# The last 256 tokens of an output projection with tokens stationary and weights moving, and another order in the opening

## The chip, the core and the metric

The kernel runs on one core of a Trainium2 chip. The metric is the device time of one execution in microseconds, taken as the median of several runs. Beside it stands the span of a profiled execution: the time from its first to its last instruction. The core has TensorE (PE; its weight loads are listed as PEld), VectorE (DVE), ScalarE (ACT), GpSimd (POOL), SyncE (SP, which here only issues DMAs), and 16 DMA engines. TensorE's clock has two levels, 1.2 and 2.4 GHz; the profile gives the granted one as a share of the higher.

## What is computed

One step of a one-layer hybrid decoder, for 512 prompt tokens and 8 sample tokens (520 together, model width 1024). Latent attention and a state-space mixer read the same normalised input; what matters here is the beginning and the end:

```python
def _rmsnorm(x, w):
    y = xf * lax.rsqrt(jnp.mean(xf * xf, axis=-1, keepdims=True) + EPS)
    return (y * w.astype(jnp.float32)).astype(x.dtype)

def _in_projection(x, lw):
    h = _rmsnorm(x, lw['norm_pre'])
    return jnp.split(h @ lw['w_in'], SPLIT_POINTS, axis=-1)

def _merge(x, o_attn, y_ssm, lw):
    mix = jnp.concatenate([o_attn, y_ssm], axis=-1)
    return x + _rmsnorm(mix @ lw['w_out'], lw['norm_post'])
```

`mix` is 520 x 2048, `w_out` 2048 x 1024.

## The kernel before

Everything lies transposed, features on the 128 partitions and tokens along the row (TT = 520, two halves of 260). A product of two float32 matrices is made of three float32r matmuls (`three`, lines 1755 to 1759): each operand is split into a rounded high half and the rest, and low x high, high x low and high x high are added in PSUM. ScalarE makes the high half (`hi`, L641), VectorE the low one (`lo`, L1077).

The program has no planner. Each engine has its own list of instructions, written out by hand, and they meet at semaphores. The weights come as ITEMS, one tile of 128 x 1024 each (0.5 MB): 40 for the projections into the layer, then 32 for the output projection (items 40 to 71; NIN = 40). SP loads item i once the low half of item i-4 is made (`load_item`), ScalarE rounds it when TensorE has used item i-4 (`hi(i+3)` in the step of item i), VectorE follows with `lo(i+3)`, and TensorE waits for it (`v_wlo`). There are four slots.

The opening. SP issues the eight tiles of x and, after tiles 1, 3 and 5, pieces 1 to 3 of the first two weight tiles; piece 0 is issued by ScalarE (L771) behind the small table `cols`. TensorE first runs six dummy products on zeros (L1962, plain float32, 256 columns), then `first_two`: the first two weight tiles piece by piece, as x and weights arrive (L1808, L1812, L1816). ScalarE rounds x and weights (L778, L783), then squares x (L647); GpSimd adds the eight squares (L1661); in the middle of item 3 TensorE adds them over partitions with a matrix of ones (`norm_total(0)`, L1842), and ScalarE makes the root `r_pre` from that (`root(0, r_pre)`, L685 and L675), which stands in its step of item 1, ahead of `hi(4)` in the step of item 2. VectorE needs `r_pre` to scale what item 0 to 2 gave (L1269) and for every output from item 3 on (L1104).

The output projection. For a half of the tokens h and a tile of 128 output features m there are 48 matmuls: 16 tiles of the 2048 inputs, three products each; the weights are stationary, 260 tokens move. An item holds 8 of the 16, so 24 matmuls. After each m ScalarE squares the sum (L669) and copies it, times `norm_post`, to `outp` (L670); GpSimd adds the squares (L1730). `out_norm_total(h)` adds them over the partitions (L1848, L1850), ScalarE makes the root (L679, L675). For the first half VectorE and GpSimd multiply by the root, add x (L1606, L1611, L1739, L1741) and SP stores, all beside the second half's matmuls. For the second half this is the end of the program: VectorE multiplies (`finish_last`, L1600), TensorE adds x for m = 0 to 3 with identity matmuls (L2189, L2192), which ScalarE copies out (L1057), VectorE adds x for m = 4 to 7 (L1634, L1635), and SP stores in four pieces (L619).

Meanwhile, during the first items of this stage, VectorE still updates the sample tokens' states (L1416, L1424), and SP loads broadcasts for that (`load_bcs`), reloads x (`xres_g`, `xres_u`) and stores the states (L517).

## Time and profile before

| | us |
|---|---|
| median of 3 runs | 506.93 (506.39 to 507.68) |
| profiled execution, its own time | 506.42 |
| its span | 504.6 |
| TensorE busy | 493.4 (98%) |
| VectorE busy | 345.6 (68%) |
| ScalarE busy | 293.4 (58%) |
| GpSimd busy | 86.2 (17%) |
| DMA | 105.72 MB, 210 GB/s in the mean |

Busy times are sums of records over the span. Matmuls are pipelined, so their records overlap: the rhythm of a stream is the distance of two starts, not the length of a record. In a timeline a line gives start, duration, engine, source line, operation, output and inputs with shapes, and how many instructions it merges; brackets say how long the engine was idle before and who released it. Weight loads, matmuls and engines other than SP are timed from their own records; for a DMA the line shows only its issue.

### The profile page before, as it was taken

The numbers are of one execution on the slowest core, as the hardware profiler recorded it, in microseconds if no ns is written. First come the engines' busy times: TensorE is split into PE (matmuls) and PEld (weight loads), VectorE is DVE, ScalarE is ACT, GpSimd is POOL, SyncE is SP. The second block draws the span as 40 slices with busy tenths as digits, with TensorE's granted clock in tenths as the row PEclk, the third lists the DMA queues.
The fourth block names the chain that finished last, engine by engine and source line by source line (L and its number), as shares of the span: only waits on it lengthen the run. The fifth ranks groups of instructions, "written<-read, shape, count | busy, mean of one in ns | idle before, by whom it ended". The sixth has DMA issues, their size and how long they took to land.

```text
span 504.6 us, 12857 instructions
## 1 busy us (share of the span) xinstructions
PE 493.4 (98%) x5002; PEld 440.3 (87%) x5002; DVE 345.6 (68%) x758; ACT 293.4 (58%) x616; POOL 86.2 (17%) x104
## 2 busy tenths in 40 slices
PE   8999999999999999999999999999999999999996
PEld 7999999999999998999999775666666699999994
DVE  5543768693856566644523698799997899996642
ACT  6543412234376473664616985689996879674532
POOL 1631000020010010000000132244554302110520
PEclk9999999999999999999999999999999999999999
DMA  8534223469898998989886542737435777889712
GB/s 307 197 128 150 81 65 103 132 212 357 280 332 281 308 294 286 326 278 332 298 279 185 60 130 49 255 92 123 142 95 184 229 251 230 296 270 376 242 58 84
DMA packets 58975, 105.72 MB, mean 210 GB/s; under 512 B 7722, under 2 KB 27859, under 8 KB 58787
## 3 DMA queue, kind: packets, MB, share of 16 engines
q1 hardware_dynamic: 58482, 104.59, 65.3%
q8 instruction: 40, 0.66, 0.5%
q10 hardware_dynamic: 432, 0.31, 0.2%
q14 instruction: 21, 0.16, 0.1%
HBM read 95.62 MB, written 7.76 MB: 205 GB/s over the span
## 4 chain that ended last, share of the span: by engine, by line
PE 80%; DVE 9%; ACT 6%; issue 3%; DMA 1%; SPq 0%; POOL 0%; DVEq 0%; ACTq 0%; POOLq 0%
PE pm L1757 17%; PE pm L1758 16%; PE pm L1759 16%; PE px L1868 3%; PE px L2056 3%; PE pm L2043 3%; PE px L1893 3%; PE pm L2075 3%; DVE w_lo L1077 2%; DVE u L1170 1%; PE px L2019 1%; PE pm L2022 1%; PE pm L2067 1%; ACT w_hi L641 1%; PE px L2058 1%
## 5 line engine op out<-in xcount | busy, mean ns | idle before, releaser
L1757 PE MATMUL pm<-xw_hi,w_lo 128*128 128x260 f32 x520 | 150.7, 290 | 0.9 <-DVE w_lo L1077 0.9
L1758 PE MATMUL pm<-xw_lo,w_hi 128*128 128x260 f32 x520 | 147.1, 283 | 0.0
L1759 PE MATMUL pm<-xw_hi,w_hi 128*128 128x260 f32 x520 | 146.9, 283 | 0.0
L641 ACT ACTIVATE w_hi<-w_raw 128x1024 fp32r<-128x1024 f32 (+1 forms) x70 | 72.4, 1037 | 73.2 <-PE pm L1759 61.0
L1077 DVE TENSOR_TENSOR w_lo<-w_raw,w_hi 128x1024 fp32r<-128x1024 f32 (+1 forms) x70 | 86.6, 1242 | 38.0 <-ACT w_hi L641 37.8
L1757 PEld LDWEIGHTS pm<-xw_hi,w_lo 128*128 128x128 f32 x520 | 98.0, 188 | 2.7 <-DVE w_lo L1077 1.1
L1758 PEld LDWEIGHTS pm<-xw_lo,w_hi 128*128 128x128 f32 x520 | 97.9, 188 | 0.1
L1759 PEld LDWEIGHTS pm<-xw_hi,w_hi 128*128 128x128 f32 x520 | 97.9, 188 | 0.0
L1757 PE MATMUL pm<-mix_hi,w_lo 128*128 128x260 f32 x224 | 63.8, 285 | 0.1
L1759 PE MATMUL pm<-mix_hi,w_hi 128*128 128x260 f32 x224 | 63.3, 283 | 0.0
L1757 PEld LDWEIGHTS pm<-mix_hi,w_lo 128*128 128x128 f32 x224 | 42.2, 188 | 0.6 <-DVE mixlo_a L1469 0.3
L1759 PEld LDWEIGHTS pm<-mix_hi,w_hi 128*128 128x128 f32 x224 | 42.2, 188 | 0.0
L761 ACT ACTIVATE alpha<-nmh 128x1 f32<-128x1 f32 x16 | 4.7, 295 | 56.1 <-DVE nmh L1183 56.1
L1170 DVE SCALAR_TENSOR_TENSOR u<-xbc,cols,u 128x511 f32<-128x511 f32 (+2 forms) x36 | 27.0, 750 | 7.0 <-ACT u L704 6.1
L1758 PE MATMUL pm<-mixlo_s,w_hi 128*128 128x260 f32 x112 | 31.7, 283 | 0.0
L1758 PE MATMUL pm<-mixlo_a,w_hi 128*128 128x260 f32 x112 | 31.6, 283 | 0.0
L1104 DVE TENSOR_TENSOR z<-pm,r_pre 128x260 f32<-128x260 f32 x32 | 13.5, 426 | 25.0 <-PE pm L1759 24.9
L1678 POOL TENSOR_TENSOR xdte<-xdt,toend 128x512 f32<-128x512 f32 x8 | 9.8, 1231 | 110.5 <-DVE xdt L1378 110.5
L1670 POOL COPY xlast<-xbc 128x11 f32<-128x11 f32 x12 | 6.0, 502 | 132.4 <-DVE xbc L1104 132.4
L1688 POOL TENSOR_SCALAR pr<-pr,rsum 128x128 f32<-128x128 f32 (+3 forms) x32 | 19.4, 606 | 49.4 <-DVE rsum L1457 48.7
L2056 PE MATMUL px<-kn,q 128*128 128x128 f32 (+3 forms) x64 | 23.1, 443 | 0.8 <-ACT pr L917 0.8
L1416 DVE SCALAR_TENSOR_TENSOR hring<-bcs,dxs,hring 128x128 f32<-128x128 f32 x64 | 23.1, 422 | 0.0
(314 smaller groups left out, 1081.9 us busy)
## 6 DMA issues: line engine op xcount, KB each, us to landing
page<-in_cache SPq DMA_DIRECT2D x128, 288.0 KB, 4.2
w_raw<-in_w_in SPq DMA_DIRECT2D x32, 512.0 KB, 5.5
w_raw<-in_w_out SPq DMA_DIRECT2D x32, 512.0 KB, 4.7
dec<-ac_dram SPq DMA_DIRECT2D x16, 256.0 KB, 10.0
hring<-in_ssm_state SPq DMA_DIRECT2D x8, 512.0 KB, 8.2
o_ssms<-hring SPq DMA_DIRECT2D x8, 512.0 KB, 6.7
w_raw<-in_w_qb SPq DMA_DIRECT2D x6, 384.0 KB, 2.9
xraw<-in_xT SPq DMA_DIRECT2D x8, 260.0 KB, 4.8
```

Source lines behind the costliest of these rows:

```text
L641: act.activation(w_hi[s][:, 0:n], w_raw[s][:, 0:n], ACT.Copy).then_inc(a_whi, 1)
L1077: dve.tensor_tensor(w_lo[s][:, 0:n], w_raw[s][:, 0:n], w_hi[s][:, 0:n].bitcast(F), ALU.subtract)\
L1170: last = dve.scalar_tensor_tensor(b[:, s:NT], xbc[:, t, 0:NT - s], col(C_CW + 4 * t + 3 - s), b[:, s:NT], ALU.mult, ALU.add)
L1416: dve.scalar_tensor_tensor(hring[b][:, t, :], bcs[b % 2][:, g, :], dxs[:, 0, t, b:b + 1], hring[b][:, t, :], ALU.mult, ALU.add).then_inc(v ...
L1688: pool.tensor_scalar(x, x, rsum[:, k:k + 1], 0.0, ALU.mult, ALU.add).then_inc(g_n, 1)
L1757: pe.matmul(out, wl, xh, start=start, stop=False)
L1758: pe.matmul(out, wh, xl, start=False, stop=False)
L1759: return pe.matmul(out, wh, xh, start=False, stop=stop)
L1868: last = pe.matmul(px[32 * j:32 * j + 32, n % 2, 64 * half:64 * half + 64], w, pages[s][:, j, c:c + 64], start=op == 0, stop=op == 4)
L1893: last = pe.matmul(px[32 * j:32 * j + 32, 3, 0:KVR], ptb[:, n % 2, c:c + 32], pages[page_slot(2 * n + half)][:, j, 0:KVR], start=half == 0 ...
L2043: last = pe.matmul(out, w_uk[:, h % 2, r, :], ckv[:, r, 0:NT], start=r == 0, stop=r == 1)
L2056: pe.matmul(px[:, n % 3, 0:w], q[:, h, P * b:P * b + P], kn[:, h % 2, 0:w], start=True, stop=False)
```

## The change

The second half of the tokens becomes the last 256 (two tiles of 128), the first half grows to 264 (FW). For the last 256 the roles change: 128 tokens are the stationary operand (high and low halves of `mix`), the weights move, 512 output features at a time, from a new layout of the same matrix (`w_tok`). The output then has tokens on the partitions and features along the row. So the sum of squares is ScalarE's own running sum (`accum_out`), one value per token, and there is no matmul with ones, no GpSimd addition, no identity matmul. `norm_post` is needed as a row on all partitions (`wrow`, loaded as a broadcast), and x as `xtok`, token by token. The first of the two halves of the features is squared before the end, and its mean enters the root as a bias. The last four items stay in their slots and are used twice, first for token tile 0, then for tile 1.

In the opening, piece 0 of the first two weight tiles is issued by SP behind x tile 0, there are five dummy products, and the first root stands one step later in ScalarE's list, behind `hi(4)`.

```diff
-         + [("out", h, m, k) for h, ms in enumerate(((range(4), (4,), (5,), (6,), (7,)), (range(6), (6,), (7,))))
-            for run in ms for k in range(2) for m in run])
+         + [("out", m, 0, k) for run in (range(4), (4,), (5,), (6,), (7,)) for k in range(2) for m in run]
+         + [("tok", f, k, k // 7) for ks in (range(4), range(4, 8)) for f in range(2) for k in ks])
+FW = TT - 2 * P
+TOK_BANKS = [[6, 0], [7, 1]]
...
         for k in range(KD):
             sp.dma_start(xraw[:, k, :], a["xT"][:, k, :]).then_inc(s_x[k], 16)
+            if k == 0:
+                for i in range(2):
+                    sp.dma_start(w_raw[i][:, 0:256], a["w_in"][i][:, 0:256]).then_inc(s_w0[0], 16)
...
             load_item(i)
+            if i == NIN + 16:
+                sp.dma_start(wrow, a["w_row"].partition_broadcast(P)).then_inc(s_pt, 16)
+            if i in (NIN + 17, NIN + 19):
+                t = (i - NIN - 17) // 2
+                sp.dma_start(xtok[:, t], a["x_tok"][:, t]).then_inc(s_pt, 16)
...
-                sp.dma_start(xres_g[:, k], a["xT"][:, k]).then_inc(s_xr, 16)
+                sp.dma_start(xres_g[:, k], a["xT"][:, k, 0:FW]).then_inc(s_xr, 16)
...
+        for t in range(2):
+            for f in range(2):
+                sp.wait_ge(v_fin, SHARE + 2 * t + f + 1)
+                c = slice(512 * f, 512 * f + 512)
+                sp.dma_start(a["o_yt"][:, t, c], outt[:, t, c]).then_inc(s_out, 16)
...
+        def tok_square(t, f):
+            n = 2 * f + t
+            act.wait_ge(p_acc, UNIT0[NIN + NOUT] + n + 1)
+            if n == 0:
+                act.wait_ge(p_ss, 7)
+            act.activation(sq[n % 2][:, 0:512], tok_bank(t, f), ACT.Square, accum_out=ss[:, 2 * t + f:2 * t + f + 1]).then_inc(a_sq, 1)
+
+        def tok_root(t):
+            act.wait_ge(a_sq, SQ0[6] + 3 + t)
+            act.wait_ge(v_tok, 4)
+            act.activation(r_tok[:, t:t + 1], ss[:, 2 * t + 1:2 * t + 2], ACT.Ln, bias=mean[:, t:t + 1], scale=1.0 / D).then_inc(a_rt, 1)
+            inverse(r_tok[:, t:t + 1], 9 + t)
...
         act.dma_start(cols, a["cols"]).then_inc(s_cols, 16)
-        for i in range(2):
-            act.dma_start(w_raw[i][:, 0:256], a["w_in"][i][:, 0:256]).then_inc(s_w0[0], 16)
...
-            if i == 1:
+            if i == 2:
                 root(0, r_pre)
...
+            if i == NIN + NOUT + 11:
+                tok_square(0, 0)
+                tok_square(1, 0)
...
-        out_root(1)
-        for m in range(SUMMED):
-            act.wait_ge(p_acc, UNIT0[-1] + m + 1)
-            act.activation(outp[:, m, halves[1]], sum_bank(m), ACT.Copy).then_inc(a_out, 1)
+        for t in range(2):
+            tok_square(t, 1)
+            tok_root(t)
...
+        def tok_weight(t, f):
+            c = slice(512 * f, 512 * f + 512)
+            dve.wait_ge(a_sq, SQ0[6] + 2 * f + t + 1)
+            dve.tensor_tensor(outt[:, t, c], tok_bank(t, f), wrow[:, c], ALU.mult).then_inc(v_tok, 1)
+
+        def tok_finish(t, f):
+            c = slice(512 * f, 512 * f + 512)
+            dve.scalar_tensor_tensor(outt[:, t, c], outt[:, t, c], r_tok[:, t:t + 1], xtok[:, t, c], ALU.mult, ALU.add)\
+               .then_inc(v_fin, 1)
...
+        dve.wait_ge(s_pt, 64)
+        tok_weight(0, 0)
+        tok_weight(1, 0)
+        for t in range(2):
+            dve.tensor_scalar(mean[:, t:t + 1], ss[:, 2 * t:2 * t + 1], 1.0 / D, EPS, ALU.mult, ALU.add).then_inc(v_tok, 1)
+        for t in range(2):
+            tok_weight(t, 1)
+            dve.wait_ge(v_tok, 5 + t)
+            dve.wait_ge(a_inv, 9 + t)
+            tok_finish(t, 0)
+            tok_finish(t, 1)
...
-        for _ in range(6):
+        for _ in range(5):
             none = qlp[:, 0].rearrange("p b n -> p (b n)")[:, 0:256]
...
+        def tok_product(i, t, j):
+            s, (_, f, kk, _) = slot(i), ITEMS[i]
+            k, c, ts = 2 * kk + j, slice(512 * j, 512 * j + 512), slice(FW + P * t, FW + P * t + P)
+            return three(tok_bank(t, f), (mixlo_a, mixlo_s)[k // 8][:, k % 8, ts], mix_hi[:, k, ts], w_lo[s][:, c], w_hi[s][:, c],
+                         k == 0, k == 15)
+
+        for i in range(NIN + NOUT, NIN + NOUT + 12):
+            pe.wait_ge(v_wlo, i + 1)
...
+        for t in range(2):
+            for i in range(NIN + NOUT + 12, len(ITEMS)):
+                pe.wait_ge(v_wlo, i + 1)
+                for j in range(2):
+                    last = tok_product(i, t, j)
+            last.then_inc(p_acc, 1)
```

## Rows read from the trace of the kernel before

**Rows 1.** Windows: stretch, length, busy PE, PEld, DVE, ACT, POOL, clock, DMA share, GB/s
```profile
403.00:449.00 46.00, 45.95 (x381) 45.61 (x381) 45.04 (x126) 36.80 (x78) 5.76 (x6) 1.00 0.79 256
```

**Rows 2.** Timeline, TensorE, item 71: its first and 24th matmul
```profile
491.88 0.28 PE L1757 MATMUL pm<-mix_hi,w_lo 128*128 128x260 f32 x1
...
494.63 0.28 PE L1759 MATMUL pm<-mix_hi,w_hi 128*128 128x260 f32 x1
```

**Rows 3.** Timeline of the ending, and the window of the last stores
```profile
494.95 0.39 ACT L669 ACTIVATE sq<-pm 128x260 f32<-128x260 f32 x1 [4.99 <-PE pm L1759]
...
497.10 2.46 DVE L1600 TENSOR_TENSOR outp<-outp,r_pre 128x520 f32<-128x520 f32 x3 [10.66 <-ACT r_pre L675]
...
500.48 0.42 DVE L1635 TENSOR_TENSOR outp<-outp,xres_u 128x260 f32<-128x260 f32 x1
...
501.30 0.52 SPq L619 DMA_DIRECT2D o_y<-outp  x1
...
500.30:503.50 3.20, 0.00 (x0) 0.00 (x0) 0.60 (x2) 0.00 (x0) 0.00 (x0) 1.00 0.95 324
```

**Rows 4.** Timeline of the opening
```profile
1.61 5.31 PE L1962 MATMUL px<-qlp 128*128 128x256 f32 x12 [1.61 <-POOL qlp L1642]
...
5.79 0.72 ACT L783 ACTIVATE w_hi<-w_raw 128x256 fp32r<-128x256 f32 x2 [1.12 <-DMA w_raw<-in_w_in]
...
6.47 0.45 PE L1962 MATMUL px<-qlp 128*128 128x256 f32 x1
...
6.54 0.86 PE L1808 MATMUL pm<-xw_hi,w_hi 128*128 128x260 f32 x4
```

**Rows 5.** Timeline from GpSimd's last square to item 4
```profile
25.32 1.30 POOL L1661 TENSOR_TENSOR sqs<-sqs,sqb 128x520 f32<-128x520 f32 x1
...
27.29 1.04 PE L1842 MATMUL px<-sqs,cm 128*128 128x260 f32 x4
...
27.93 0.92 ACT L685 ACTIVATE r_pre<-px,epsc 128x260 f32<-128x260 f32 x2 [8.09 <-PE px L1842]
...
30.45 1.23 DVE L1077 TENSOR_TENSOR w_lo<-w_raw,w_hi 128x1024 fp32r<-128x1024 f32 x1 [5.78 <-ACT w_hi L641]
...
30.57 0.28 PE L1759 MATMUL pm<-xw_hi,w_hi 128*128 128x260 f32 x1
31.73 0.39 PE L1757 MATMUL pm<-xw_hi,w_lo 128*128 128x260 f32 x1 [0.88 <-DVE w_lo L1077]
```

**Rows 6.** Timeline, TensorE, value projection: matmuls of 512 columns
```profile
282.80 0.40 PE L1759 MATMUL pm<-uv_hi,ck_hi 128*128 128x512 f32 x1
...
284.85 0.39 PE L1759 MATMUL pm<-uv_hi,ck_hi 128*128 128x512 f32 x1
```

**Rows 7.** ScalarE's timeline with a sum, then groups by form: busy us, mean ns
```profile
317.41 0.69 ACT L917 ACTIVATE pr<-px,nmx 128x512 f32<-128x512 f32 x1 [0.90 <-DVE nmx L1451]
317.99 0.19 ACT L917 ACTIVATION_READ_ACCUMULATOR pr<-px,nmx 128x1 f32 x1
...
L755 ACT ACTIVATE nmx<-nmx 128x1 f32<-128x1 f32 x2 | 0.6, 280 | 0.0
...
L1465 DVE TENSOR_TENSOR u<-pm,z 128x512 f32<-128x512 f32 x8 | 5.5, 682 | 0.0
...
L1170 DVE SCALAR_TENSOR_TENSOR u<-xbc,cols,u 128x510 f32<-128x510 f32 x12 | 9.0, 750 | 0.4
```

**Rows 8.** Output projection: w_lo, a window, a wait; and the page's broadcasts
```profile
442.82 2.90 DVE L1077 TENSOR_TENSOR w_lo<-w_raw,w_hi 128x1024 fp32r<-128x1024 f32 x2
...
450.00:454.00 4.00, 4.00 (x35) 4.00 (x34) 4.00 (x14) 1.97 (x3) 0.00 (x0) 1.00 1.01 316
...
458.12 1.06 ACT L641 ACTIVATE w_hi<-w_raw 128x1024 fp32r<-128x1024 f32 x1 [3.29 <-DMA w_raw<-in_w_out]
...
dec<-ac_dram SPq DMA_DIRECT2D x16, 256.0 KB, 10.0
```

More of the change, by code:

```diff
@@ L49 @@
     UNIT0.append(_u)
-    _u += {"in": 2, "qb": 4, "out": _it[3] if _it[0] == "out" else 0}[_it[0]]
+    _u += 2 if _it[0] == "in" else 4 if _it[0] == "qb" else _it[3] * (2 if _it[0] == "tok" else 1)
 UNIT0.append(_u)
 NIN_UNITS = UNIT0[NIN]
-BANKS = [[0, 1, 2, 3, 0, 1, 2, 3], [0, 1, 2, 3, 6, 7, 0, 1]]
-HALVES = [sum(it[0] == "out" and it[3] == 0 for it in ITEMS[:i + 1]) for i in range(len(ITEMS))]
+FW = TT - 2 * P
+TOK_BANKS = [[6, 0], [7, 1]]
+HALVES = [sum(it[0] in ("out", "tok") and it[3] == 0 for it in ITEMS[:i + 1]) for i in range(len(ITEMS))]
 NSTEP = NPAGE
@@ L71 @@
 T_E0, T_E1 = range(2)
[L74 removed]
+NORM_TILES = [8, 3, 2, 4, 4, 8]
 NORM_WIDTH = [D, QR, KVR, 512, 512, D]
@@ L612, in _ @@
         for m in (0, 1, 5, 2, 3, 6, 4, 7):
[L613 to L619 removed]
+            store_out(m)
+        for t in range(2):
[3 more added lines that the diff above has]
+                sp.dma_start(a["o_yt"][:, t, c], outt[:, t, c]).then_inc(s_out, 16)
         sp.wait_ge(s_ssm, 16)
@@ L1627, in _ @@
             if 0 <= done < SHARE:
-                finish(0, done)
-                residual(0, done)
-        dve.wait_ge(a_inv, 9)
-        for n in range(len(LAST)):
-            finish_last(n)
-        dve.wait_ge(v_scaled, SHARE + len(LAST))
-        dve.tensor_tensor(outp[:, 4:7, halves[1]], outp[:, 4:7, halves[1]], xres_g[:, 4:7, halves[1]], ALU.add).then_inc(v_fin, 1)
-        dve.tensor_tensor(outp[:, 7, halves[1]], outp[:, 7, halves[1]], xres_u[:, halves[1]], ALU.add).then_inc(v_fin, 1)
+                finish(done)
+                residual(done)
+        dve.wait_ge(s_pt, 64)
[9 more added lines that the diff above has]
+            tok_finish(t, 1)
     @block.gpsimd
@@ L1745, in _ @@
             if i % 2 and 1 <= m <= 6:
-                out_add(0, m - 1)
+                out_add(m - 1)
         for m in range(SHARE, 8):
-            out_finish(0, m)
-        for j in range(6):
-            out_add(1, j)
+            out_finish(m)
     @block.tensor
@@ L2148, in _ @@
         group_sum(1)
-        for i in range(NIN, len(ITEMS)):
-            s, (_, h, m, k2) = slot(i), ITEMS[i]
-            n = 8 * h + m
+        for i in range(NIN, NIN + NOUT):
+            s, (_, m, _, k2) = slot(i), ITEMS[i]
             pe.wait_ge(v_wlo, i + 1)
             if k2 == 0:
-                if n >= 14:
-                    pe.wait_ge(a_out, n - 5)
-                elif n in (12, 13):
+                if m >= 4:
+                    pe.wait_ge(a_out, m - 3)
+                elif m == 0:
@@ L2170, in _ @@
             xl = (mixlo_a, mixlo_s)[k2]
             for k in range(8):
-                if n == 0:
+                if m == 0:
                     pe.wait_ge((v_mla, v_mls)[k2], k + 1)
                 c = slice(P * k, P * k + P)
-                last = three(out_bank(h, m), w_lo[s][:, c], w_hi[s][:, c], xl[:, k, halves[h]],
-                             mix_hi[:, 8 * k2 + k, halves[h]], k2 == 0 and k == 0, k2 == 1 and k == 7)
+                last = three(out_bank(m), w_lo[s][:, c], w_hi[s][:, c], xl[:, k, 0:FW],
+                             mix_hi[:, 8 * k2 + k, 0:FW], k2 == 0 and k == 0, k2 == 1 and k == 7)
@@ L2177, in _ @@
             last.then_inc(p_acc if k2 == 1 else p_half, 1)
+        def tok_product(i, t, j):
[5 more added lines that the diff above has]
+            pe.wait_ge(v_wlo, i + 1)
+            if i == NIN + NOUT:
+                pe.wait_ge(v_y, 8)
+            if i == NIN + NOUT + 4:
+                pe.wait_ge(a_out, 6)
+            if i == NIN + NOUT + 8:
+                pe.wait_ge(v_mls, 9)
+            for j in range(2):
+                for t in range(2):
+                    last = tok_product(i, t, j)
+                    if ITEMS[i][3] and j == 1:
+                        last.then_inc(p_acc, 1)
+            if not ITEMS[i][3]:
+                last.then_inc(p_half, 1)
@@ L2182, in _ @@
             if i == NIN + NOUT + 4:
-                out_norm_total(0)
-        out_norm_total(1)
-        pe.wait_ge(s_xr, 128)
-        pe.wait_ge(a_out, 14)
-        for m in range(SUMMED):
-            pe.matmul(sum_bank(m), cm[:, M_ID, :], xres_g[:, m, halves[1]], start=True, stop=False)
-        for m in range(SUMMED):
-            pe.wait_ge(v_scaled, SHARE + m // 2 + 1)
-            pe.matmul(sum_bank(m), cm[:, M_ID, :], outp[:, m, halves[1]], start=False, stop=True).then_inc(p_acc, 1)
+                out_norm_total()
+        for t in range(2):
+            for i in range(NIN + NOUT + 12, len(ITEMS)):
+                pe.wait_ge(v_wlo, i + 1)
+                for j in range(2):
+                    last = tok_product(i, t, j)
+            last.then_inc(p_acc, 1)
     return ctx
```

151 lines of the change are left out of this document (67 added, 84 removed).

## The prediction

> **What bounds the kernel now.** I read the page first: TensorE is busy 98% of a span of 504.6 us, so nearly everything that shortens the span must shorten TensorE's own stream or the two ends where it has no full stream. Then the windows by stage, the timelines of the opening and of the ending, and the releasers of idle times. They show three places that the change touches.
>
> The output projection is one unbroken stream of 768 matmuls of 260 columns; in 403 to 449 us TensorE is busy 45.95 of 46 us [rows 1]. Its rhythm is read between two starts, since records overlap: item 71, the last, starts a matmul at 491.88 and its 24th at 494.63, so 23 steps take 2.75 us, 0.1196 us each [rows 2]. VectorE is busy 45.04 of the same 46 us [rows 1]: it prepares the low halves of the weights only just in time.
>
> After the last matmul (its record ends at 494.91 [rows 2]) comes 9.7 us in which TensorE has little to do: total of squares, root, scaling, the identity matmuls that add x, the last stores. The chain runs from ScalarE's square at 494.95 through three VectorE products (497.10 to 499.56) and two sums to 500.90; the last store is issued at 501.30, and the DMA engines are full until about 503.5 [rows 3].
>
> In the opening TensorE runs six dummy products until 6.92 us, 12 records of 0.43 to 0.45 us, the last from 6.47; the first real product starts behind them, at 6.54 by its record, and four of them are through by 7.40, 0.12 us each from 6.92. The first weights only land at 5.79 [rows 4]. Later there is one real stall: a product starts at 30.57 and the next, due at 30.69, at 31.73, 1.04 us late, and its record of 0.39 in place of 0.28 loses 0.1 more: 1.14 us. The cause is an order on ScalarE: it waits for the squares' total (8.09 us idle), computes the root, and only then rounds weights 4; VectorE's w_lo follows at 30.45, and TensorE waits for that [rows 5].
>
> **Part 1, the projection's matmuls.** Removed: the 384 matmuls of 260 columns for the second half of the tokens. Added: 192 of 512 (16 k tiles, 3 products, 2 token tiles, 2 feature halves). The first half grows from 260 to 264 columns, so the sum of columns is equal, 199,680 in both. What changes is the number. The same three-product pattern with 512 moving columns runs in the value projection: from 282.80 to 284.85 are nine steps, 0.2278 us each [rows 6]. With 0.1196 at 260 that is a slope of 0.00043 us per column and some 0.008 us that each matmul costs besides; at 264 columns 0.1213. Before: 768 x 0.1196 = 91.85. After: 384 x 0.1213 + 192 x 0.2278 = 46.58 + 43.74 = 90.32. Gain 1.5 us, all on the path. Starts are given to 0.01 us, which over nine steps is 0.001 each and 0.2 on the 192: bounds 1.2 and 1.8. That a new PSUM bank comes every three matmuls costs nothing by these rows: in the opening the bank changes at every product and the step is 0.12 as well [rows 4].
> The Trainium skill, TensorE: Matmul & The Clock Gate, section Back-to-back issue gap, gives about 131 ns per matmul at 512 columns for a stream of weight load and matmul, and N/2.4 + 2.5 ns for the isolated gap. By the first the 192 would take 25 us and the gain would be 20 us; this trace has 228 ns in just such a stream and speaks against it. By the second the gain would be 192 x 2.5 = 0.5 us.
>
> Per item still one tile of 1024 weight columns comes in, and costs ScalarE and VectorE what it did; an item of 12 matmuls takes 2.73 us in place of 2.87, against about 1.2 us of VectorE for its w_lo. The last four items are passed twice, once for each token tile. Item 71's rounding now queues behind two squares (0.77 each) on ScalarE: these begin about 0.5 us before item 67 ends, so the high half is ready some 2.1 us and the low half 3.4 us after it, and TensorE wants it after 18 matmuls, 4.1 us. Cover 0.7 us.
>
> **Part 2, the ending.** The first token tile ends under the second's 24 matmuls (5.5 us); what is left is the second one. From the end E of the last matmul: ScalarE's square of 512 with its sum, 0.75 (317.41 to 318.18 for the exponential of that size and its sum [rows 7]) to E+0.8; logarithm and exponential on one column, 0.28 each [rows 7], to E+1.4; beside them VectorE's product from PSUM, 0.68 [rows 7], E+0.85 to E+1.5; then two scalar_tensor_tensor of 512 at 0.75 [rows 7], which overlap by 0.1, to E+2.3 and E+3.0. Before, the same point is 500.90, E+6.0 [rows 3]: 3.0 us less. The POOL additions, the ones and identity matmuls, and four copies are gone with it. The stores: before, 1.07 MB in four issues (130 KB a feature tile) fill the engines from 500.3 to 503.5, at 324 GB/s in the mean [rows 3], and the span ends 1.1 us later. After, only 2 x 256 KB are left at the end: issued at E+2.35 and E+3.05, moving 0.85 later (499.45 to 500.3 before), at that rate 0.81 each, the last one until E+4.7, then the same 1.1, or less: E+5.7 against E+9.7. Gain 4.0 us; bounds 3.0 (chain alone) and 4.4.
> New waits: VectorE's wait for the loads of wrow and xtok stands behind its last w_lo and nothing else; the loads are issued 50 us before. Its waits for the roots hold only the finishing sums.
>
> **Part 3, what is added beside the stream.** wrow and two xtok loads, 1.5 MB, are issued at items 56, 57 and 59, near 435 to 445 us; the x reload before them shrinks by 1.05 MB, but that was earlier (406 to 428). There the DMA engines are full: share 1.01 at 316 GB/s in 450 to 454, and a weight load kept ScalarE waiting 3.29 us at 458.12 [rows 8]. 1.5 MB are 4.7 us at that rate; the mean share up to 449 is 0.79 [rows 1], so of the 16 us from 434 to 450 some 3 are free for it. The rest delays the loads behind it by some 2 us. The cover: the w_lo pair at 442.82 is of items 55 and 56 and ends at 445.72 [rows 8]; item 56 starts 15 items of 2.87 and 1.1 us of extra products before 491.88 [rows 2], at 447.7, 2.0 us later. Such covers are thin because VectorE is late, not the loads: between a load's landing and its w_lo lie its rounding and VectorE's queue, so a later landing is partly taken up there. I take 0 and keep 2 us for the range. The three issues themselves, 0.4 us each, cost nothing: SP's queue waits for each w_lo before each weight load.
>
> **Part 4, the opening.** One of six dummies less: 0.86 us. The first weights move from ScalarE's queue to SP's, behind the first x tile only; the bytes ahead of them are 0.58 MB and no longer shared, so they land near 5 us, before the dummies end at 6.06. The seven x tiles behind are issued 0.9 us later, but each landing is set by the bytes ahead of it, which from tile 2 on are the same, so they land when they did, within 0.3. The dummies run at 0.43 us a record of 256 columns in two passes, the 1.2 GHz level, and the real ones at 0.12, the 2.4 GHz level; the rise lies between 6.47 and 6.92 [rows 4]. If it stays there, the real products from 6.06 on run at half rate until then and give back 0.2 to 0.4. Net 0.55, bounds 0 and 0.86. The Trainium skill, same page, section The HAM clock gate, says that the window which lifts the clock runs freely and does not start with the kernel; by that rule the rise stays or scatters, which agrees with counting only part of the 0.86.
> A second limit: the ones matmul at 27.29 needs POOL's sum of squares, ready at 26.62 [rows 5]; TensorE can come 0.6 us earlier there and no more, and 0.55 fits.
> The root moved behind weights 4: ScalarE rounds them at about 20 to 21, VectorE follows at 25, and the 1.14 us stall goes. Next late is r_pre: the root itself still follows the total; VectorE's three products, first outputs and w_lo 5 then end near 33, and TensorE, 5.75 us per item of 48, wants item 5 at 35.9. Gain 1.14 (bounds 0.8 and 1.15). Opening: 1.7 us. TensorE's stream follows without slack, so it carries to the end.
>
> **Sum.** 1.7 + 1.5 + 4.0 = 7.2 us off the profiled execution's 506.42 (span 504.6) gives 499.2; the median of the runs shown is 506.93, 0.5 above the profiled one: 499.7.
>
> **Rivals.**
> (a) The opening's dummy gives nothing, because the clock or POOL holds TensorE: 0.5 less, 500.3. For it: POOL's 0.6 us. Against: the stall's 1.14 does not hang on it. 0.11.
> (b) DMA in the output stage: a weight load or the state broadcast behind it (bcs 7, issued after the new loads) comes late enough to stop TensorE by 1 to 2.5 us: 501.3. For it: DMA share 1.0, VectorE's 98%. Against: the covers of part 3. 0.2.
> (c) With activations as the stationary operand and a bank change every three, a 512-column matmul takes 0.233 us in place of 0.2278: then halving the number saves 0.5 in place of 1.5, 500.7. The steady steps [rows 6] and the opening's bank changes speak against it. 0.05. (The skill's isolated gap comes to the same 0.5.)
> (d) Slower: the broadcast of wrow is not one of bandwidth. The page has 10.0 us to landing for a 256 KB broadcast of dec [rows 8]; if a 512 KB one held the queue for 20 us, at SP's place behind item 56, the loads would starve. It decides from 7.2 us of gain plus about 1.5 of cover, a delay of 8.7 us; at 18 us of delay the time is 506.9 + 9.3 = 516. Against it: it has 128 runs of 4 KB where dec has four of 512 bytes for each of its 128 rows. 0.04.
> (e) The change does less than it says: the last stores and the opening keep their times (the ending gains only the chain's 3.0, and the stall at 31 is replaced by one for r_pre, 1.1 lost): gain 3.0 + 1.5 + 0.6, 501.8. 0.08.
> (f) A wait that no row shows takes 5 us or more back: 505 to 508, within 0.3%. 0.05.
> The forecast holds 0.47.
>
> **Chances.** A measurement here can tell about 0.3%, 1.5 us, from no change. The forecast, (a), (b), (c) and (e) are faster by more: 0.91. Within 0.3% is (f), 0.05, slower is (d), 0.04. Range 498.6 to 502.4: the forecast with its bounds, (a), (c), (e) and most of (b).
>
> **What would show it.** Right: tok matmuls 0.228 apart, 264-column ones 0.121; TensorE's first real product near 6.1; no gap near 30; about 5.7 us from the last matmul to the end. Wrong: waits of TensorE for w_lo between 440 and 475, a lower granted clock beyond 7 us, a wait at the ones matmul near 27, or a last store that lands over 3 us after its issue.

## The result and the profile after

The changed kernel takes 502.25 us (median of 4 runs, 501.54 to 503.04) against 507.12 of before beside it (4 runs): ratio 0.991, 95% interval 0.9897 to 0.9922. It is faster, by about 4.9 us in place of the 7.2 forecast; 499.7 was forecast, with a range up to 502.4, so the median lies at the range's far end. The profiled execution takes 501.84 with a span of 500.0, against 506.42 and 504.6.

The page's head, of the changed kernel: busy time and share of the span of each engine.

```profile
span 500.0 us, 12403 instructions
PE 486.9 (97%) x4788; PEld 426.5 (85%) x4788; DVE 347.2 (69%) x763; ACT 289.8 (58%) x606; POOL 82.4 (16%) x98
```

Three marks on TensorE's stream divide the 4.6 us between the spans: the first product of item 4 (the expectations below call it the second; it is the one that stalled at 31.73 [rows 5]), the first product of the output projection, and E, the end of the last weight product.

| profiled execution | before | changed | gained |
|---|---|---|---|
| item 4, first product | 31.73 | 31.39 | 0.3 |
| output projection starts | 400.61 | 400.98 | -0.4 |
| from there to E | 94.30 | 93.13 | 1.2 |
| E to the end | 9.7 | 5.9 | 3.8 |

So the ending and the projection came nearly as forecast (4.0 and 1.5), and the opening's 1.7 us is gone: already at item 4 only 0.3 is there, and at 401 us TensorE is late.

The ending, timeline of the changed kernel (start, duration, engine, line, operation, in brackets the idle time before it and its releaser); it answers to [rows 3]:

```profile
493.71 0.40 PE L1789 MATMUL pm<-w_hi,mix_hi 128*128 128x512 f32 x1
494.14 0.60 ACT L686 ACTIVATE sq<-pm 128x512 f32<-128x512 f32 x1 [4.31 <-PE pm L1789]
494.64 0.20 ACT L686 ACTIVATION_READ_ACCUMULATOR sq<-pm 128x1 f32 x1
494.86 0.69 DVE L1622 TENSOR_TENSOR outt<-pm,wrow 128x512 f32<-128x512 f32 x1 [3.42 <-ACT sq L686]
494.87 0.29 ACT L692 ACTIVATE rsum<-nmx 128x1 f32<-128x1 f32 x1
495.19 0.20 ACT L698 ACTIVATE rsum<-rsum 128x1 f32<-128x1 f32 x1
495.59 1.42 DVE L1627 SCALAR_TENSOR_TENSOR outt<-outt,rsum,xtok 128x512 f32<-128x512 f32 x2
496.37 1.00 SPq L630 DMA_DIRECT2D o_yt<-outt  x2
```

From E = 494.11 the sums end at 497.01, E+2.9 (forecast E+3.0), and the span at 500.03, E+5.9 (forecast E+5.7).

The projection, same view: where the 264-column products end and the 512-column ones start, and the last of them after 489 us. It answers to [rows 2] and [rows 6].

```profile
447.79 0.28 PE L1789 MATMUL pm<-mix_hi,w_hi 128*128 128x264 f32 x1
447.91 0.28 PE L1787 MATMUL pm<-mix_hi,w_lo 128*128 128x264 f32 x1
448.03 0.28 PE L1788 MATMUL pm<-mixlo_s,w_hi 128*128 128x264 f32 x1
448.14 0.29 PE L1789 MATMUL pm<-mix_hi,w_hi 128*128 128x264 f32 x1
448.27 0.40 PE L1787 MATMUL px<-w_hi,mixlo_a 128*128 128x512 f32 x1
...
489.08 0.39 PE L1787 MATMUL pm<-w_hi,mixlo_s 128*128 128x512 f32 x1
...
493.01 0.39 PE L1789 MATMUL pm<-w_hi,mix_hi 128*128 128x512 f32 x1
```

From 489.08 to 493.01 are 17 steps, 0.231 us each; over all 187 undisturbed steps of that kind the mean is 0.2321, and 0.1213 at 264 columns (380 steps). No wait for w_lo is among them. The windows of the stretch (length, busy PE, PEld, DVE, ACT, POOL, clock, DMA share, GB/s; against [rows 8]) show full DMA engines, and a TensorE that never stops:

```profile
448.00:456.00 8.00, 8.00 (x38) 6.53 (x37) 7.86 (x31) 4.26 (x9) 0.00 (x0) 1.00 1.02 385
456.00:470.00 14.00, 14.00 (x63) 11.45 (x62) 8.60 (x13) 7.48 (x11) 3.89 (x4) 1.00 1.02 403
```

The opening, timelines of GpSimd, VectorE and TensorE, against [rows 5]:

```profile
20.55 7.22 POOL L1694 TENSOR_TENSOR sqs<-sqs,sqb 128x520 f32<-128x520 f32 x4
...
23.96 1.22 DVE L1100 TENSOR_TENSOR w_lo<-w_raw,w_hi 128x1024 fp32r<-128x1024 f32 x1
...
24.24 2.11 POOL L1694 TENSOR_TENSOR sqs<-sqs,sqb 128x520 f32<-128x520 f32 x1
...
26.50 1.28 POOL L1694 TENSOR_TENSOR sqs<-sqs,sqb 128x520 f32<-128x520 f32 x1
...
26.55 0.28 PE L1789 MATMUL pm<-xw_hi,w_hi 128*128 128x260 f32 x1
27.92 1.11 PE L1872 MATMUL px<-sqs,cm 128*128 128x260 f32 x4 [1.09 <-POOL sqs L1694]
28.68 0.47 PE L1787 MATMUL pm<-xw_hi,w_lo 128*128 128x260 f32 x1
...
31.39 0.28 PE L1787 MATMUL pm<-xw_hi,w_lo 128*128 128x260 f32 x1
```

The stall at item 4 is gone (its products follow each other), but a new one of 1.09 us stands before the ones matmul. TensorE comes there 0.6 us earlier than before, and GpSimd's last addition ends 1.16 us later, at 27.78 in place of 26.62. The addition that ran beside w_lo 4, which the change moved there, took 2.11 us instead of 1.30.

Two smaller losses follow in this execution. At 110 us TensorE waits 0.52 us for queries that VectorE makes (0.30 in before), after VectorE had waited 0.32 us for a DMA at 100.92; that costs 0.22 us. At 120 us TensorE waits for a page of the cache, which costs 0.6.

```profile
119.55 0.29 PE L1898 MATMUL px<-page,qr 128*32 128x64 f32 x8
120.23 0.65 PE L1898 MATMUL px<-page,qlp 128*32 128x64 f32 x32 [0.38 <-DMA page<-in_cache]
```

### The profile page after: what moved, and what is told of

Its sections match the earlier page's. It is cut to its first block, busy times and chain, and to the rows that moved or that the text cites. A ratio compares the mean times of both kernels' runs of the same rounds, so it can differ in the third digit from the quotient of the medians.

```text
span 500.0 us, 12403 instructions
## 1 busy us (share of the span) xinstructions
PE 486.9 (97%) x4788; PEld 426.5 (85%) x4788; DVE 347.2 (69%) x763; ACT 289.8 (58%) x606; POOL 82.4 (16%) x98
## 4 chain that ended last, share of the span: by engine, by line
PE 75%; DVE 7%; ACT 6%; issue 3%; SPq 3%; DMA 3%; POOL 2%; DVEq 0%; ACTq 0%; POOLq 0%
PE pm L1787 15%; PE pm L1788 15%; PE pm L1789 15%; PE pm L2105 3%; PE px L2086 3%; PE px L1898 3%; PE pm L2073 3%; PE px L1923 3%; POOL sqs L1694 2%; DVE u L1193 1%; PE px L1788 1%; PE px L1789 1%; PE px L1787 1%; PE px L2049 1%; PE pm L2052 1%
## 5 line engine op out<-in xcount | busy, mean ns | idle before, releaser
L1787 PE MATMUL pm<-mix_hi,w_lo 128*128 128x264 f32 x128 | 36.9, 288 | 0.0
L1789 PE MATMUL pm<-mix_hi,w_hi 128*128 128x264 f32 x128 | 36.3, 283 | 0.0
L1787 PEld LDWEIGHTS pm<-mix_hi,w_lo 128*128 128x128 f32 x128 | 24.1, 188 | 0.5 <-issue 0.2
L1789 PEld LDWEIGHTS pm<-mix_hi,w_hi 128*128 128x128 f32 x128 | 24.1, 188 | 0.0
L2105 PE MATMUL pm<-pt,v 128*128 128x512 f32 (+3 forms) x64 | 22.4, 448 | 0.6 <-DVE u L1488 0.6
L1447 DVE CUSTOM_DVE_ANT_0 prod<-hring,bcs 128x128 f32<-128x128 f32 x64 | 22.2, 401 | 0.4
```

Source lines behind the costliest of these rows:

```text
L1447: dve.tensor_tensor_reduce(prod[:, t % 4, :], hring[b][:, t, :], bcs[b % 2][:, 2 + g, :], 1.0, 0.0, ALU.mult, ALU.add, ys[:, t, b:b + 1]). ...
L1787: pe.matmul(out, wl, xh, start=start, stop=False)
L1789: return pe.matmul(out, wh, xh, start=False, stop=stop)
L2105: pe.matmul(pm[:, 3, P * kb:NT], v[:, kb, VH * h:VH * h + VH], pt[:, toff(kb):toff(kb) + NT - P * kb], start=kb == 0, stop=kb == 3).then_i ...
```

## Experiments

Each kernel is the changed one with the edit shown, unless it says otherwise. Marks are of its profiled execution; ratios are to before, measured beside it. Before has 31.73, 400.61, and E at 494.91. The runs were made on several chips: the median of before beside them was 507.12 us for the changed kernel, the opening of before, the root of before, the page earlier and the ones matmul later; 506.40 for the opening alone, w_lo 4 held and the weights on ScalarE's queue; 506.68 for the last three and the same again. Medians are comparable within such a group; many of the intervals overlap, and then the argument rests on the marks.

| kernel | median us | ratio, 95% | item 4 | projection starts | E |
|---|---|---|---|---|---|
| changed | 502.25 | 0.9897 to 0.9922 | 31.39 | 400.98 | 494.11 |
| the same again | 501.22 | 0.9876 to 0.9908 | 31.83 | 400.39 | 493.52 |
| opening of before | 501.76 | 0.9884 to 0.9917 | 31.79 | 400.54 | 493.69 |
| opening alone | 506.39 | 0.9989 to 1.0007 | 32.06 | 400.78 | 495.11 |
| root of before | 501.68 | 0.9887 to 0.9924 | 31.64 | 400.32 | 493.45 |
| page earlier | 501.49 | 0.9880 to 0.9929 | 31.77 | 400.63 | 493.75 |
| ones matmul later | 500.46 | 0.9865 to 0.9918 | 30.83 | 399.38 | 492.51 |
| w_lo 4 held | 500.23 | 0.9863 to 0.9901 | 31.24 | 399.53 | 492.68 |
| later, weights on ScalarE's queue | 500.48 | 0.9869 to 0.9904 | 30.36 | 399.58 | 492.72 |
| all three | 499.64 | 0.9845 to 0.9881 | 30.34 | 398.59 | 491.73 |
| all three, six dummies | 499.64 | 0.9852 to 0.9915 | 30.36 | 398.69 | 491.83 |
| later and held | 500.57 | 0.9866 to 0.9905 | 30.20 | 398.43 | 491.57 |

### Is the opening's gain hidden later, or did it never arise?

The opening of before in the changed kernel:

```
-                for i in range(2):
-                    sp.dma_start(w_raw[i][:, 0:256], ...)   # behind the first x tile
+        for i in range(2):
+            act.dma_start(w_raw[i][:, 0:256], ...)
-            if i == 2:
+            if i == 1:
                 root(0, r_pre)
-        for _ in range(5):
+        for _ in range(6):
```

> The changed kernel with the whole opening of the kernel before: six dummy products, first weights on ScalarE's queue, root ahead of weights 4. Only the projection and the ending are new. Theory 1 (a lead is absorbed): in the changed kernel TensorE is 0.44 us ahead of before at 32 us, 0.24 ahead at 111 us, and 0.37 behind from 120 us on, because VectorE meets the turned queries at 100.92 (a DMA) and TensorE meets the second page at 120.23 (a DMA). Then the opening is worth nothing at the end: this kernel takes 501.9 to 502.7 us, 0.990 to 0.992 of before, the same as the changed one. Theory 2 (the forecast's: TensorE's stream follows without slack): the opening is worth its 0.45 us or more at the end; this kernel takes 502.7 if it is what the trace shows at 32 us, and 503.9 if it is the 1.7 of the forecast.

Measured: 501.76, the same as the changed kernel within either interval, with item 4 at 31.79 and the projection's start at 400.54. The opening is worth nothing. Its own marks are those of before, so what follows them is the new projection and ending alone: E is 1.2 us earlier, and the end another 3.8.

The reverse, the kernel before with nothing but the new opening:

> The kernel before with nothing new but the opening (five dummies, first weights on SyncE's queue, root behind weights 4). Two theories of where the forecast's 1.7 us went. Theory 1 (it never arose): the later x tiles and GpSimd's slower addition take it back within the first 32 us; item 4's second product starts 0.34 us earlier to 0.05 later than in before (31.4 to 31.8), and the time is within 0.4 us of before: ratio 0.999 to 1.000. Theory 2 (it arises and is hidden by the new output stage): then here it shows, 1.7 us off before, ratio 0.9966.

Measured: ratio 0.9998 (0.9989 to 1.0007). No difference. As a net gain it never arose: item 4 comes at 32.06, 0.3 us later than in before, behind a wait of 1.32 us.

```profile
21.21 7.24 POOL L1662 TENSOR_TENSOR sqs<-sqs,sqb 128x520 f32<-128x520 f32 x4
...
26.99 0.28 PE L1760 MATMUL pm<-xw_hi,w_hi 128*128 128x260 f32 x1
28.59 1.11 PE L1843 MATMUL px<-sqs,cm 128*128 128x260 f32 x4 [1.32 <-POOL sqs L1662]
```

Over the five executions that have the new opening unaltered (changed, again, page earlier, operands exchanged below, opening alone) the projection starts at 400.98, 400.39, 400.63, 400.26 and 400.78, in the mean 400.61: the figure of before's one execution. The scatter is 0.7 us.

### What took the stall's 1.14 us back?

The root alone put back:

```
-            if i == 2:
+            if i == 1:
                 root(0, r_pre)
```

> The changed kernel with the root back ahead of weights 4 (five dummies and SyncE's queue stay). Theory 1: moving the root only exchanged the stall at item 4 (1.14 us) for a longer one at the ones matmul, since VectorE's w_lo 4, free of the root, now runs beside one of GpSimd's additions and that takes 2.11 us instead of 1.30. So here all GpSimd additions after the second are 1.30, the ones matmul comes near 27.2, the stall before item 4 is back, and item 4's second product starts near 32.1, 0.6 to 0.7 later than in the changed kernel; the end differs by less than that, 502.2 to 502.9. Theory 2: the move is worth its 1.14 us wherever it lies: item 4 near 32.6 and the end at 503.4.

Measured: as the first theory has it where the mechanism is concerned. No addition of GpSimd but the fourth is slow, the ones matmul starts at 27.13 without a wait, and the stall before item 4 is back (30.48 to 31.64). But item 4 is not 0.6 later than in the changed kernel; 31.64 lies amid the 31.39 to 32.06 of the new order. The two stalls are worth the same, and the time shows no difference.

VectorE's w_lo 4 held until the additions are done:

```
+            if i == 2:
+                dve.wait_ge(g_sq, 7)
             if 4 <= i + 2 < NIN:
                 lo(i + 2)
```

> The changed kernel, but VectorE's w_lo of weights 4 also waits for GpSimd's seventh addition of squares. Theory 1 (the two engines get in each other's way): all GpSimd additions but the fourth (beside w_lo 3) are 1.30 us, the sum is ready 0.8 us earlier, near 27.0 to 27.6, the wait at the ones matmul shrinks from 1.1 to 1.5 us to 0.3 to 0.8, and item 4 starts 0.8 us earlier against GpSimd's first addition; w_lo 4 ends near 28.6, well before TensorE wants it. Since TensorE's lead carried to the end with the ones matmul met later, the time falls by 0.8 against the 501.7 of the opening's other forms: 500.9. Theory 2 (the slow addition is a matter of the addition, not of its neighbour): it stays at 2.1 us and nothing moves.

Measured: 500.23, ratio 0.9863 to 0.9901. By ratio this overlaps the changed kernel's; its E, 492.68, is 0.7 to 1.4 us earlier than in the four executions with the new ending and the new opening unaltered (493.41 to 494.11). GpSimd's last four additions take 6.43 us in place of 7.22 to 7.24, the wait is 0.54, item 4 comes at 31.24 although the squares began 0.6 us later than in the changed kernel's execution.

```profile
21.20 6.43 POOL L1696 TENSOR_TENSOR sqs<-sqs,sqb 128x520 f32<-128x520 f32 x4
...
27.66 1.23 DVE L1100 TENSOR_TENSOR w_lo<-w_raw,w_hi 128x1024 fp32r<-128x1024 f32 x1 [3.22 <-POOL sqs L1696]
...
27.77 1.12 PE L1874 MATMUL px<-sqs,cm 128*128 128x260 f32 x4 [0.54 <-POOL sqs L1696]
```

The slow addition is thus the neighbour's doing: 0.8 us for one w_lo beside it. The same 2.11 us was in the trace of before, in the fourth addition, which runs beside w_lo 3, and no step of the prediction had looked at it. VectorE's and GpSimd's timelines of before:

```profile
19.87 1.24 DVE L1077 TENSOR_TENSOR w_lo<-w_raw,w_hi 128x1024 fp32r<-128x1024 f32 x1 [0.97 <-ACT w_hi L641]
...
20.17 2.11 POOL L1661 TENSOR_TENSOR sqs<-sqs,sqb 128x520 f32<-128x520 f32 x1
```

The Trainium skill, SBUF — State Buffer, section Who interferes with whom, says that a VectorE instruction with two SBUF inputs contends with a GpSimd instruction that reads SBUF, and calls the port pair that they share an exclusive lock; w_lo is such an instruction, and by that rule the stretched addition could have been foreseen. The traces agree: the stretched addition is 0.79 to 0.86 us longer in every one of them. They also show that the two take turns. In all 21 such pairs, over 14 executions, w_lo ends 1.08 to 1.13 us after the end of the addition before, however early it started (it lasts from 1.22 to 2.36 us), and the stretched addition ends 1.15 to 1.18 us after w_lo.

TensorE meets the total later:

```
-                    if (i, r, k) == (3, 1, 0):
+                    if (i, r, k) == (3, 1, 3):
                         norm_total(0)
```

> The changed kernel, but TensorE meets the ones matmul of the first squares' total three groups of three matmuls later in item 3 (1.07 us of other products ahead of it). Theory 1: GpSimd's sum ends at 27.8 whatever TensorE does, so the wait of 1.09 us at the ones matmul shrinks to under 0.1, the root comes no later, and item 4 starts 1.0 us earlier (30.3 to 30.5 in place of 31.39). What of it is left at the end tells of slack: 501.2 if TensorE's lead carries through, 502.2 if the meetings with DMAs between 100 and 120 us absorb it. Theory 2 (forecast's reading): the next limit is the root for the first outputs; then TensorE waits for r_pre at item 4 or 5 and the time is unchanged, with a wait of 1 us near 33 to 36.

Measured: 500.46. The wait is 0.31, item 4 comes at 30.83, and no wait for r_pre follows. TensorE's lead over before is 0.90 us at item 4, 1.2 at the projection's start, and nothing of it is lost to the end. So my own theory of absorption fell here: a lead does carry through. What the prediction says of TensorE's stream, that it follows without slack, holds, but for single meetings with a DMA such as those at 110 and 120 us. The medians (500.46 against 501.49 to 501.76 for the three neighbours on this chip) go the same way, though the intervals overlap.

### Is the page's wait part of the change?

```
+            if i == 17:
+                load_pages(0)
             for n in steps(i + 1):
-                load_pages(2 * n)
+                if n:
+                    load_pages(2 * n)
                 load_pages(2 * n + 1)
```

> The changed kernel, but the first page's four loads are issued one item earlier (near 103 us in place of 108), where the DMA engines are busy for 0.24 to 0.74 of the time; the second page's stay behind weights 20 and so are issued some 3.3 us earlier than before. Theory 1: TensorE's wait for the second page (0.38 us at 120.23, and the weight load before it 0.5) goes, TensorE keeps its lead of 0.24 us at 111 and stands 0.6 us earlier at the start of the output projection (400.35 in place of 400.95): 501.6 us. Theory 2: another load is late in its place (the weights of item 20, the turned queries), or the page wait was one run's accident: then no difference, 502.2.

Measured: 501.49, no wait for the page; but the lead to be kept was not there in this execution (item 4 at 31.77), and E is where the opening of before has it. Its reference tells more:

> The changed kernel itself, unaltered, as a reference on this chip. 501.7 to 502.3 us; its wait for the second page near 120 us, seen in one execution of it and in none of the six other kernels with the same page loads, should be gone if it was that execution's accident.

Measured: 501.22 (500.86 to 501.33), and the wait is absent with the page loads unchanged:

```profile
119.56 0.29 PE L1898 MATMUL px<-page,qr 128*32 128x64 f32 x8
119.67 0.63 PE L1898 MATMUL px<-page,qlp 128*32 128x64 f32 x32
```

It was that one execution's accident, 0.6 us of its 501.84, and stands in none of the other profiled executions.

### What are the first loads' queue and the dummy worth?

```
-                for i in range(2):
-                    sp.dma_start(w_raw[i][:, 0:256], ...)
+        for i in range(2):
+            act.dma_start(w_raw[i][:, 0:256], ...)
-                    if (i, r, k) == (3, 1, 0):
+                    if (i, r, k) == (3, 1, 3):
```

> The changed kernel with the ones matmul met three groups later, and the first weight loads back on ScalarE's queue; five dummies stay. It differs from the run with the later ones matmul by the queue alone. Theory 1 (the two loads on SyncE's queue delay the x tiles behind them): squares start at 14.6 us in place of 14.9 to 15.4, GpSimd's sum ends 0.4 to 0.8 earlier, near 27.5, TensorE does not wait at the ones matmul (0.25 us there before), and item 4 starts at 30.4 to 30.6 in place of 30.83: 500.1 us. Theory 2 (x tiles land when they did, as the forecast had it; the later squares are the accident of a run): no difference, 500.46; the weights, 0.6 to 1.0 later, then even delay the first real product, 500.8.

Measured: the mechanism as in the first theory and more of it, the time as in the second (500.48). The squares begin at 13.88; on SyncE's queue, on the same chip, they began at 15.14, 15.58 and 15.60. ScalarE's rows show why; first the opening alone, then this kernel (rounding of x tiles, and its waits for them):

```profile
6.54 0.73 ACT L779 ACTIVATE xw_hi<-xraw,cols 128x520 fp32r<-128x520 f32 x1 [0.57 <-DMA xraw<-in_xT]
8.18 0.73 ACT L779 ACTIVATE xw_hi<-xraw,cols 128x520 fp32r<-128x520 f32 x1 [0.90 <-DMA xraw<-in_xT]
...
10.75 0.73 ACT L779 ACTIVATE xw_hi<-xraw,cols 128x520 fp32r<-128x520 f32 x1 [0.61 <-DMA xraw<-in_xT]
```

```profile
6.47 1.33 ACT L798 ACTIVATE xw_hi<-xraw,cols 128x520 fp32r<-128x520 f32 x2
7.71 0.71 ACT L803 ACTIVATE w_hi<-w_raw 128x256 fp32r<-128x256 f32 x2
8.33 1.42 ACT L798 ACTIVATE xw_hi<-xraw,cols 128x520 fp32r<-128x520 f32 x2
```

With the weights on SyncE's queue the squares begin 0.4 to 1.7 us later within each group of kernels on one chip (14.95 to 15.44 against 14.60, 15.14 to 15.60 against 13.88, 15.14 and 15.34 against 13.97 and 14.14). Item 4 then comes at 30.36, a lead of 1.37 us over before, of which 1.04 is there at the projection's start. In the other kernels with repairs the lead grows by 0.3 to 0.65 us between the same two marks; that is why this kernel is no faster than the one with the later ones matmul alone. The traces show two places. At 110 us TensorE waits 0.73 us for VectorE's queries, 0.30 in before; VectorE had waited for the turned queries, a DMA. In this kernel and in before:

```profile
100.11 0.70 DVE L1169 TENSOR_TENSOR sq<-q_turned,sinT 128x520 f32<-128x520 f32 x1 [0.53 <-DMA q_turned<-q]
110.25 0.66 PE L1945 MATMUL px<-cm,sq 128*128 128x128 f32 x4 [0.73 <-DVE q L1171]
```

```profile
111.31 0.66 PE L1916 MATMUL px<-cm,sq 128*128 128x128 f32 x4 [0.30 <-DVE q L1149]
```

That takes 0.43 us of the lead; the other kernels with repairs wait there 0.2 us at most and gain 0.1 to 0.2. The second place is 306 us: before and the kernels that do not hold w_lo 4 wait 0.29 us for VectorE's xdt, and the four kernels that hold it do not, which brings them 0.35 us. Why holding w_lo 4 does away with a wait so much later is open.

All three together, and the same with the sixth dummy:

```
+            if i == 2:
+                dve.wait_ge(g_sq, 7)
...
-        for _ in range(5):
+        for _ in range(6):
```

> The changed kernel with three repairs of its opening at once: first weights on ScalarE's queue again, the ones matmul three groups later, w_lo 4 behind GpSimd's last addition of squares; five dummies stay. In the single repairs TensorE stood 1.36 us (queue and later ones matmul), 0.90 (later alone) and 0.48 (w_lo 4 held alone) ahead of before at item 4, and 1.0 to 1.1 ahead at 400 us in all three. Theory 1 (leads carry): GpSimd's sum is ready near 26.5 us, no wait at the ones matmul, item 4 at 30.3, the r_pre root 1 us earlier, and the time 499.9 to 500.2. Theory 2 (something between 100 and 400 us caps the lead near 1.1 us): 500.3 to 500.5, no better than the single repairs.

> The three repairs, with six dummies instead of five. Forecast's term: a dummy less is worth 0.55 us net: this kernel 0.55 slower than the one with five. Rival: the sixth dummy costs nothing, since with five of them the first real products wait for weights and x (they start at 6.2 to 6.4 us in place of 6.54) and run at the half clock until 6.6 to 7.1 us: under 0.3 us between the two.

Measured: 499.64 both times (499.45 to 499.68 with five dummies, ratio 0.9845 to 0.9881; 499.35 to 504.52 with six), so both the forecast's 0.55 and the cap on the lead fall: the leads of 1.39 and 1.37 us at item 4 are 2.02 and 1.92 at the projection's start. The first real product waits for the weights either way, 0.69 us behind five and 0.47 behind six:

```profile
6.33 0.73 PE L1839 MATMUL pm<-xw_hi,w_hi 128*128 128x260 f32 x4 [0.69 <-ACT w_hi L803]
```

```profile
6.34 0.73 PE L1839 MATMUL pm<-xw_hi,w_hi 128*128 128x260 f32 x4 [0.47 <-ACT w_hi L803]
```

With the weights on SyncE's queue:

> The later ones matmul and the held w_lo 4, with the first weights on SyncE's queue as in the changed kernel. Against the same with ScalarE's queue it tells what the queue is worth once nothing else waits for the squares: on SyncE's queue the eight squares began at 14.94 to 15.60 us in six executions, on ScalarE's at 13.88 to 14.60 in three. Theory 1: GpSimd's sum then ends near 27.2 to 27.7 in place of 26.5, before TensorE meets it (27.8 to 28.0), so nothing is lost but what the first products wait for x: 0 to 0.3 us slower than with ScalarE's queue. Rival: later x tiles hold TensorE itself: over 0.5 slower.

Measured: 500.57 (0.9866 to 0.9905), the profiled execution 499.28. Medians 0.9 apart, intervals that overlap, and marks (30.20, 398.43, 491.57) slightly ahead of those with ScalarE's queue. Unclear; the queue costs nothing that these runs can show once nothing waits for the squares. The kernel with all three beats both originals: 499.45 to 499.68 against 500.86 to 501.33 of the changed one on the same chip.

### Why 0.232 us for 512 columns?

```
+            v = (i - NIN - NOUT) // 2
+            if v == 1:
+                return three(..., xl[:, 0:P], xh[:, 0:P], w_lo[s][:, c], w_hi[s][:, c], ...)
+            if v == 2:
+                return three(..., w_lo[s][:, cw], w_hi[s][:, cw], xl[:, 0:512], xh[:, 0:512], ...)
+            if v == 3:
+                return three(..., xh[:, ts], xh[:, ts], w_hi[s][:, c], w_hi[s][:, c], ...)
```

> The changed kernel with three pairs of items of the token half replaced in their operands, so the last 256 rows of the result are not the reference's: items 58 and 59 take columns 0 to 127 of the same activation tiles as the stationary operand; items 60 and 61 exchange the roles (weights stationary, 512 activation columns moving); items 62 and 63 issue one and the same product three times (no low halves). Items 56, 57 and 64 on stay. The changed kernel's token steps are 0.232 us in the mean, scattered from 0.226 to 0.241, and the same to the nanosecond in each execution, whatever else runs. Theory 1 (a matter of the roles): 0.232 with weights moving, 0.2266 with activations moving in items 60 and 61. Theory 2 (a matter of where the stationary 128 columns lie): 58 and 59 fall to 0.227. Theory 3 (a change of operands from one product to the next costs it): 62 and 63 fall to 0.227. Theory 4 (512 columns in a long stream cost 0.232 whatever they hold; the 0.2278 of the forecast came from a few steps that were not typical): all 0.232.

Measured in one execution (501.11 us), mean step in us: 0.2328 in items 56 and 57, 0.2316 in 58 and 59, 0.2307 in 60 and 61, 0.2323 in 62 and 63, 0.2326 in 64 and 65. The changed kernel has 0.2326, 0.2317, 0.2321, 0.2315 and 0.2318 in the same items. The roles exchanged, ten steps of item 61:

```profile
462.83 0.39 PE L1788 MATMUL pm<-mixlo_a,w_hi 128*128 128x512 f32 x1
...
465.13 0.39 PE L1789 MATMUL pm<-mix_hi,w_hi 128*128 128x512 f32 x1
```

The fourth theory stands nearest: in a long stream 512 columns cost 0.231 to 0.233 whatever they hold. The exchanged roles are 0.0014 us a step faster, a quarter of what the first theory asks. The change of PSUM banks does not cost it either: in the changed kernel items 56 to 67 change the bank every three products, items 68 to 71 keep one for 24, and the means are 0.2321 and 0.2319. The single steps lie between 0.225 and 0.241. What decides a single step stays open.

## Why the prediction was wrong, point by point

The sign and the mechanism of two of the three terms were right; the sum was 2.3 us too large, and three quarters of that is one term, the opening's 1.7. The step that failed is an overlap in part 4: GpSimd's sum of squares was taken as ready at 26.62 us whatever the change moved. It came 1.2 to 1.8 us later, 0.8 of that because w_lo 4 now ran beside an addition and the rest because the squares began later, and TensorE waited for it; a wait at the ones matmul was among the prediction's own signs of being wrong. That the median of 502.25 still lies within the range is luck: the room up to 502.4 had been kept for other rivals.

**Ending, 4.0 forecast: 3.8.** The chain by its steps ended at E+2.9 for E+3.0. E to the end is 5.91 to 5.93 in all twelve executions with the new ending. The 0.2 is in the last store: from the end of the sums to the end of the span it is 3.0 us, and the forecast had 2.7.

**Projection, 1.5 forecast: 1.2.** From the projection's start to E it is 93.12 to 93.15 in all executions with the new projection, against 94.30. The 264-column step was right (0.1213). The 512-column step was mis-sized: 0.2321 for 0.2278, 192 x 0.0043 = 0.8 us, rival (c) in its size, though not for its reason: the bank changes cost nothing and the roles a third of it at most. The step of before, 0.1200 over 758 steps for the 0.1196 of 23, gives 0.3 back. By steps alone the gain would be 768 x 0.1200 - 384 x 0.1213 - 192 x 0.2321 = 1.0; the rest is mostly a pair of longer steps in before at 424.26 us (0.19 and 0.23) that the changed kernel does not have and that I had not counted. The failed step was to take the nine steps of [rows 6] as the rhythm and to bound it by the resolution of the times; the same value projection has 35 undisturbed steps with a mean of 0.2287. Nine neighbours say little of the spread between stretches. The Trainium skill's 131 ns, which I had set beside it (TensorE: Matmul & The Clock Gate, section Back-to-back issue gap), is as far off as the trace of before said.

**Loads beside the stream, 0 forecast: 0.** Rival (b) had 0.2. TensorE waited for no w_lo between 440 and 475 us, at a DMA share of 1.02.

**Opening, 1.7 forecast: 0.0** (mean start of the projection 400.61 in both). Three steps of part 4 failed:

- *The x tiles "land when they did, within 0.3".* The second tile landed at 6.32 us in place of 5.25, and the squares began later by 0.4 to 1.7 us within a chip. I had reasoned that a landing is set by the bytes ahead of it. That the queue of the two weight loads decides is shown; that it is their two issues, of 0.43 us each ahead of every later issue, is argued and not tested apart.
- *TensorE can come 0.6 us earlier at the ones matmul.* That took GpSimd's sum at 26.62 for fixed. It hangs on the squares, so on the x tiles, and on what VectorE does beside it: 0.8 us for w_lo 4. It ended 1.2 us later in the changed kernel and 1.8 later in the opening alone.
- *The 1.14 us stall goes, next late is r_pre.* The stall went, and the next late thing was that sum, in front of the stall rather than behind it: 0.79 to 1.32 us in the five executions with the new opening. I had looked for a wait behind the edit, on the root's path, and not for what the moved w_lo ran beside.

The dummy's 0.55 was right in its bounds only: in those five executions TensorE reached its last product before the ones matmul at 26.55 to 27.07 where before had 27.17, and with ScalarE's queue the sixth dummy is free. Rival (a) named both suspects, the clock and GpSimd, but let them have only the dummy's 0.5: "the stall's 1.14 does not hang on it". It did. Rival (e) had "the stall at 31 is replaced" with 501.8, for another reason and at 0.08.

## What to carry to other kernels

When a step is moved earlier, list what runs on the other engines at its new place, and look in the trace for the same pair side by side: here the price of w_lo beside a GpSimd addition stood in the trace of before, as one addition of seven that took 2.1 us. A wait of TensorE on a slow sum can be paid with work that is there anyway: three groups of products moved ahead of it were worth about 1 us (E at 492.51 against 493.45 to 493.75 for its neighbours on the same chip). And a rhythm that is multiplied by 192 is to be read over as many steps as the trace has, not over nine neighbours.

## What the runs showed of the hardware that I had not expected

- A GpSimd addition of 128x520 takes 1.30 us alone and 2.09 to 2.16 beside a VectorE w_lo of 128x1024, in each of the executions, and w_lo itself 1.22 to 2.36 in place of 1.22: it gets through 1.08 us after the addition before it ends, as if it had waited for that.
- The steps of the 512-column stream vary from 0.225 to 0.241 us, but not from run to run: two kernels whose streams were 0.4 us apart (the changed one and that with the opening of before) show the same sequence of 191 steps to the nanosecond (its first ones are 232, 237, 232, 235, 231, 234 ns), and six others have it, or differ by 1 ns in some of the steps. The mean does not follow the load of the DMA engines: 0.2320 in items 56 to 63 and 0.2322 in items 64 to 71, while their share falls from 1.02 (456 to 470 us) to 0.40 (470 to 490).
- In three of the executions with five dummies the first real products ran at 0.21 to 0.22 us a step of 260 columns, half the later rate, until 6.7 to 7.1 us (a fourth has one such step); in the changed kernel's profiled one they ran at 0.12 from 5.8 on. The granted clock reads 1.00 in both stretches, so for so short a stretch it does not tell the two rates apart. The first four real products with the old root order, and in the changed kernel:

```profile
5.69 1.43 PE L1838 MATMUL pm<-xw_hi,w_hi 128*128 128x260 f32 x4
```

```profile
5.49 0.83 PE L1838 MATMUL pm<-xw_hi,w_hi 128*128 128x260 f32 x4
```
